# Expert weights in pieces of 4 MB instead of 2 MB, with the order of work around them

## The chip, the core and the metric

The kernel runs on one core of a Trainium2 chip. The metric is the device time of one execution in microseconds. The engines named here are TensorE (PE, with its weight loads as PEld), VectorE (DVE), ScalarE (ACT), GpSimd (POOL) and SyncE (SP), which issues nearly all DMAs; 16 DMA engines move the data between HBM and SBUF.

## The reference, cut to what matters

One decoder block over 256 tokens of width 1024, all in fp32. First a mixer (retention, pooling, gates, an output product) adds to the residual `x`. Then a mixture of experts, which holds most of the bytes: 32 experts, each with a `w_gate_up` of 1024 x 2048 (8 MB) and a `w_down` of 1024 x 1024 (4 MB). Last a gated embedding (PLE) and a norm.

```python
logits = xt @ w_router + b_router;  top_val, top_idx = lax.top_k(logits, 4);  top_w = softmax(top_val)
def expert_block(xblk, e):                       # the tokens that chose expert e
    gu = xblk @ w_gate_up[e] + b_gate_up[e]
    gate, up = minimum(gu[:, :1024], 7), clip(gu[:, 1024:], -7, 7)
    return ((up + 1) * (gate * sigmoid(1.702 * gate))) @ w_down[e] + b_down[e]
x = x + sum over the 4 experts of a token of top_w * expert_block(...)
ple_gate = sigmoid(rms_norm(x, g_ple) @ w_ple_gate)
y = rms_norm(x + ple_gate * (p @ w_ple_proj), g_final)
```

## The kernel before, in words

**The mixer** (until about 270 us) streams its weights in 1 MB chunks, splits each into a high and a low part and multiplies in three products. Its last product, with `w_out`, has four turns (two halves of the contraction by two column halves); DVE adds each result to `x`, PE transposes `x`, and the router product, the logits and the top four follow.

**The experts** come in 16 pairs. The first 64 tokens of each of the two experts of a pair are gathered side by side (128 columns), so one expert's products fill one half of the output partitions and the other expert's the other half. Further tokens of an expert would be done by `more_pairs`, a loop behind a branch on the largest count; with this input no expert has more than 64 tokens and every engine only passes the branch.

**The weights** go through `ring`, 20 units of 8 KB per partition (1 MB each). `UNITS` units make a place; with `UNITS = 2` there are ten places of 2 MB, and a piece is 256 rows of `w_gate_up` (two rows, 16 KB, to a partition) or 512 rows of `w_down` (four rows, 16 KB). A pair has 8 up pieces and 4 down pieces. Pair 0 alone is loaded in 16 single units of 1 MB (`load_fine`), as the mixer leaves them. The class `Ring` fixes for every piece its place and the count of `used` (pieces that PE is through with) at which the place is free; SP waits for that count and issues the load, strictly in order (`load_big`, L511 and L516 for up and down). Piece 0 goes to a late place before the last mixer units, piece 1 behind the logits. From turn 12 on the last place is given up (`retired`): it takes the PLE projection weights and `p`, and the ring goes on with nine places. The last four down pieces may only go to the places in `LAST_DOWN`, and SP waits for each of them until pieces of the down before it are used. The four gate weight loads of PLE (`w_ple_gate`, 2 KB rows) come last.

**A turn on PE** (`pair_turn`): transposes of the slot weights of pair turn-2 (L899), transposes of the activation of pair turn-1 (`act_to_width`, L882; ACT copies them to `actT`), the bias of this pair into four PSUM banks, the scatter of pair turn-2 back to tokens, `gate_up` of this pair (64 matmuls, 128 instructions in the profile), the gather of pair turn+1, and `down` of pair turn-1 (32 matmuls, 64 instructions). All matmuls pass one helper, so L614 is their line. Around `gate_up`, step `c` of 8 needs row block `c` of both experts, so both experts' pieces are waited for at each new pair of pieces and given up together. Behind turn 11 come the rest of the routing, behind turn 12 the output bias (`output_bias`, four matmuls and four adds), behind turn 13 the embedding projection (`project_ple`).

**On DVE**, a turn reads the slot weights, adds the scattered rows to `x`, makes the next one-hot and the slot weights, clamps gate and up out of PSUM (`clamp`, L1526 and L1527), multiplies (`activate`, L1531, then waits for ACT's sigmoid, then L1535) and reads the gathered tokens (`read_gather`, L1522) into `hg`. In turn 1 (`is_first`) all of that stands between `gate_up(0)` and `gate_up(1)`.

**The end**: behind turn 15 PE scatters pair 14, does the down of pair 15, ACT copies its rows, PE scatters them, DVE adds and passes `more_pairs`, PE transposes `x`, and 96 gate products of PLE follow, then the last norm and the store.

Of the kernel before, what the change touches and what calls it, by code (L numbers as in the profile page):

```python
# [12 lines left out]
P = 128  # L13
# [37 lines left out]
UNITS = 2  # L51
# [18 lines left out]
class Ring:  # L70
# [3 lines left out]
    def __init__(self):  # L74
# [5 lines left out]
        for g in range(BIGS):  # L80
# [5 lines left out]
            had[at] += 1  # L86
# [76 lines left out]
def build(nc, t):  # L163
    ctx = ExitStack()
    with ctx:
# [113 lines left out]
        g_final = late[:, D:2 * D]  # L279
        tail_scratch = ring[:, LAST_DOWN[4], 0:D]  # L280
# [17 lines left out]
        hT_hi, ypT_hi, yrT_hi, mT_hi = map(sem, ("hT_hi", "ypT_hi", "yrT_hi", "mT_hi"))  # L298
        pool_projected = sem("pool_projected")
# [25 lines left out]
        fine_loaded = mixer_loaded + [sem(f"fine_loaded{i}") for i in range(MIXER_SLOTS, FINE)]  # L325
        gate_loaded = [sem(f"gate_loaded{i}") for i in range(len(PLE_RAW))]
# [23 lines left out]
        def is_fine(s, pair):  # L350
            return s is first and pair == 0

# [107 lines left out]
        def _(sp):  # L460
# [52 lines left out]
            def load_down(at, m, e):  # L513

                w = t["w_down"][0, bass.ds(e, 1), DOWN_ROWS * P * m:DOWN_ROWS * P * (m + 1), :]
                sp.dma_start(place(at), w.rearrange("e (p j) n -> p (e j n)", j=DOWN_ROWS)).then_inc(loaded[at], 16)  # L516

            def load_big(pair, q, down):
# [4 lines left out]
                if down:  # L523
                    load_down(RING.place[g], q // 2, 2 * pair + q % 2)
# [52 lines left out]
            for q in range(DOWNS):  # L577
                load_big(PAIRS - 1, q, True)

# [16 lines left out]
            more_pairs("sp", sp, body, skipped, before=(used, ALL_USED))  # L596
# [15 lines left out]
        def _(pe):  # L612
# [189 lines left out]

            for turn in range(4):
                half, n = turn // 2, turn % 2
                for which in range(2):
# [13 lines left out]
            pe.wait_ge(x_ready, 2 * TILES)  # L819
            for j in range(2, 4):  # L820
                transpose_bank(x, 4 + j, j, xT_psum)
# [53 lines left out]
            def act_to_width(s, pair):  # L875

                for half in range(2):
                    pe.wait_ge(s.act_ready, 2 * pair + (half + 1 if DOWN_ROWS == 4 else 2))
                    for j in range(4):
                        c = 4 * half + j  # L880
                        start = DOWN_ROWS * P * (c // DOWN_ROWS)
                        last = pe.transpose(ps[:, 6 + half, j * P:(j + 1) * P],  # L882
# [3 lines left out]
            def down(s, pair, bank=4):  # L886

                for c in range(KD):
# [4 lines left out]
                    both(s, pair, down_weights, actT, c, D, bank, c % DOWN_ROWS == DOWN_ROWS - 1)  # L893
# [8 lines left out]
            def scatter(s, pair, actT_read=None):  # L902
# [3 lines left out]
                for i in range(4):  # L906
                    n, tile = i // 2, i % 2
                    if actT_read is not None and n:
                        pe.wait_ge(s.actT_ready, actT_read + i - 2)
# [83 lines left out]
            act_to_width(first, PAIRS - 1)  # L993
# [713 lines left out]
```

## Time and profile before

| | |
|---|---|
| median of 3 runs | 1245.41 us (1245.08 to 1246.34) |
| profiled execution, its span | 1246.63 us, 1244.8 us |
| PE busy, PEld, DVE, ACT | 1152.2 (93%), 595.8, 391.9, 201.1 us |
| mean granted TensorE clock | 0.978 |
| HBM read, mean rate | 455.28 MB, 367 GB/s |
| up pieces, down pieces | 120 and 64 loads of 2048 KB, median 35.6 and 33.6 us to landing |
| chain that ended last | PE 63%, DMA 33%, DVE 2%, ACT 1% |

The profiled execution is one of its own and lies 1.2 us above the median; 1.8 us of it are outside the span. PE's busy share does not say that PE sets the pace: its matmuls are pipelined, and a stretch with a DMA share near 1 is the stream's. "us to landing" counts from the issue, so it holds the time that a load stands in the queue.

### The profile page before, as it was taken

How to read it: one execution, taken by the hardware profiler on the slowest of the kernel's cores; microseconds unless marked ns; L12 is line 12 of the kernel's file. 1: busy time of each engine (PE TensorE's matmuls, PEld its weight loads, DVE VectorE, ACT ScalarE, POOL GpSimd, SP SyncE). 2: the span in 40 equal slices, each digit the busy share in tenths (PEclk: the TensorE clock that was granted, in tenths of full speed). 3: DMA queues.
4: the chain of work that ended last, by engine and by line, in shares of the span. 5: the costliest groups of instructions: out<-in, count | busy, mean ns of one | idle time of the engine just before them, and what ended most of it. 6: DMA issues, size and time to landing. Idle time of an engine off the chain costs nothing.

```text
span 1244.8 us, 12377 instructions
## 1 busy us (share of the span) xinstructions
PE 1152.2 (93%) x5340; PEld 595.8 (48%) x5341; DVE 391.9 (31%) x620; ACT 201.1 (16%) x267; POOL 8.2 (1%) x19
## 2 busy tenths in 40 slices
PE   7999999989899999888898989898989899999887
PEld 5888888873343443334242434333333334343235
DVE  6964755721221321212120303121222222221126
ACT  6354544420000000000000000000000000000024
POOL 0000010000000000000000000000000000000000
PEclk9999999989899999999999999999999989999899
DMA  9855455888899999999999999999999999999970
GB/s 342 306 171 167 128 193 199 337 352 336 331 430 426 428 429 426 429 426 428 428 428 428 429 425 428 429 428 428 425 428 428 424 429 427 427 427 428 401 279 34
DMA packets 56100, 457.16 MB, mean 367 GB/s; under 512 B 5342, under 2 KB 6796, under 8 KB 30252
## 3 DMA queue, kind: packets, MB, share of 16 engines
q1 hardware_dynamic: 54284, 453.29, 88.2%
q10 hardware_dynamic: 1760, 3.06, 0.8%
q8 instruction: 43, 0.70, 0.2%
q14 instruction: 13, 0.11, 0.0%
HBM read 455.28 MB, written 1.05 MB: 367 GB/s over the span
## 4 chain that ended last, share of the span: by engine, by line
PE 63%; DMA 33%; DVE 2%; ACT 1%; issue 0%; SPq 0%; DVEq 0%; POOLq 0%; POOL 0%; ACTq 0%
PE ps L614 61%; DMA ring<-in_w_down 23%; DMA ring<-in_w_gate_up 9%; PE ps L882 1%; PE ps L621 1%; DMA x<-in_x 0%; PE ps L899 0%; DVE B L1522 0%; ACT B L1192 0%; SPq L516 0%; DVE over_xn L1313 0%; DVE ring L1568 0%; DVE B L1535 0%; DVE x L1450 0%; DVE B L1531 0%
## 5 line engine op out<-in xcount | busy, mean ns | idle before, releaser
L614 PE MATMUL ps<-ring,B 128*64 128x512 f32 (+1 forms) x3120 | 694.9, 600 | 59.0 <-DMA ring<-in_w_gate_up 36.7
L614 PEld LDWEIGHTS ps<-ring,B 128*64 128x64 f32 (+1 forms) x3120 | 239.1, 140 | 500.7 <-issue 498.0
L1526 DVE TENSOR_SCALAR B<-ps 128x1024 f32<-128x1024 f32 x16 | 19.6, 1225 | 456.7 <-PE ps L614 456.7
L614 PE MATMUL ps<-w_split,over_BhT 128*128 128x512 f32 x480 | 152.5, 394 | 2.7 <-DVE w_split L1305 2.7
L1305 DVE TENSOR_TENSOR w_split<-ring,w_split 128x1024 fp32r<-128x1024 f32 x88 | 105.7, 1223 | 69.2 <-ACT w_split L1069 67.3
L1183 ACT ACTIVATE B<-B 128x1024 f32<-128x1024 f32 x16 | 16.9, 1056 | 632.5 <-DVE B L1531 632.5
L1069 ACT CAST w_split<-ring 128x1024 fp32r<-128x1024 f32 x88 | 91.1, 1055 | 102.4 <-PE ps L614 102.0
L614 PEld LDWEIGHTS ps<-w_split,over_BhT 128*128 128x128 f32 x480 | 90.3, 190 | 21.5 <-issue 3.1
L614 PE MATMUL ps<-w_split,over_xn 128*128 128x512 f32 x256 | 100.1, 391 | 0.0
L614 PEld LDWEIGHTS ps<-const,xn 128*128 128x128 f32 x512 | 63.6, 202 | 13.2 <-issue 13.2
L614 PE MATMUL ps<-const,xn 128*128 128x128 f32 x512 | 66.6, 290 | 0.5 <-DVE const L1503 0.5
L1546 DVE TENSOR_TENSOR x<-x,ps 128x512 f32<-128x512 f32 x64 | 44.0, 688 | 66.0 <-PE ps L614 66.0
L614 PE MATMUL ps<-B,const 128*128 128x512 f32 x128 | 60.6, 617 | 1.2 <-ACT B L1192 1.2
L614 PE MATMUL ps<-w_split,over_B 128*128 128x512 f32 x224 | 61.6, 390 | 0.0
L1192 ACT COPY B<-ps 128x1024 f32<-128x1024 f32 x16 | 16.2, 1012 | 229.3 <-PE ps L614 229.3
L614 PEld LDWEIGHTS ps<-w_split,over_xn 128*128 128x128 f32 x256 | 48.3, 189 | 10.2
L1539 DVE COPY const<-ps 128x256 f32<-128x256 f32 x16 | 6.8, 425 | 139.7 <-PE ps L899 139.7
L614 PEld LDWEIGHTS ps<-w_split,over_B 128*128 128x128 f32 x224 | 41.8, 188 | 8.5
L614 PEld LDWEIGHTS ps<-B,const 128*128 128x128 f32 x128 | 23.6, 195 | 31.4 <-issue 31.3
L1535 DVE TENSOR_TENSOR B<-B 128x512 f32<-128x512 f32 x32 | 22.2, 692 | 19.6 <-ACT B L1183 19.1
L1522 DVE TENSOR_TENSOR B<-ps,vecs 128x512 f32<-128x512 f32 x32 | 22.1, 691 | 6.4 <-PE ps L614 5.4
L882 PE MATMUL ps<-const,B 128*128 128x128 f32 x128 | 19.6, 301 | 4.5 <-DVE B L1522 4.5
(151 smaller groups left out, 458.6 us busy)
## 6 DMA issues: line engine op xcount, KB each, us to landing
ring<-in_w_gate_up SPq DMA_DIRECT2D x120, 2048.0 KB, 35.6
ring<-in_w_down SPq DMA_DIRECT2D x64, 2048.0 KB, 33.6
ring<-in_w_in SPq DMA_DIRECT2D x28, 1024.0 KB, 5.4
ring<-in_w_gate_up SPq DMA_DIRECT2D x16, 1024.0 KB, 9.2
ring<-in_w_branch SPq DMA_DIRECT2D x8, 1024.0 KB, 7.0
ring<-in_w_out SPq DMA_DIRECT2D x4, 1024.0 KB, 5.0
ring<-in_w_ple_gate SPq DMA_DIRECT2D x4, 1024.0 KB, 14.9
const<-in_const ACTq DMA_DIRECT2D x1, 1592.0 KB, 9.2
```

Of the source, the lines that this page charges most:

```text
L614: return pe.matmul(out, lhsT, rhs, start=start, stop=stop, skip_group_check=True)
L621: last = pe.transpose(ps[:, bank, kk * SEQ + i * P:kk * SEQ + (i + 1) * P], src[:, i, c * P:(c + 1) * P], ident)
L882: last = pe.transpose(ps[:, 6 + half, j * P:(j + 1) * P], gate[:, start + c % DOWN_ROWS:start + DOWN_ROWS * P:DOWN_ROWS], ident)
L1069: nc.scalar.copy(split_of(p)[:, 0, :], piece_of(p)).then_inc(hi_ready, 1)
L1183: nc.scalar.activation(gate, gate, ACT.Sigmoid, scale=ALPHA).then_inc(s.sig_ready, 1)
L1192: nc.scalar.copy(slot_rows, two_banks(bank)).then_inc(s.os_ready, 1)
L1305: post(ve.tensor_tensor(lo, piece_of(p), hi.bitcast(F32), ALU.subtract), lo_ready)
L1522: step(ve.tensor_tensor(hg[:, 4 * b:4 * b + 4, :], bank_cols(6 + b, 4), across(g, P), ALU.mult), s.hg_ready)
L1526: step(ve.tensor_scalar(gate, two_banks(0), LIMIT, None, ALU.min))
L1535: step(ve.tensor_tensor(gate[:, columns], up[:, columns], gate[:, columns], ALU.mult), s.act_ready)
L1539: step(ve.tensor_copy(scatterT, ps[:, 3, 0:SEQ]), s.st_ready)
L1546: step(ve.tensor_tensor(z, z, ps[:, SUM_BANKS[i], :], ALU.add), s.acc_done)
```

## The change

- `UNITS = 4`: five places of 4 MB. An up piece is 512 rows (four rows, 32 KB, to a partition), a down piece all 1024 rows (eight rows, 32 KB). A pair has 4 up and 2 down pieces; a down needs both of its pieces at its first step. The one late place (units 16 to 19) is loaded behind the logits.
- The last down (pair 15) is loaded in four halves of 2 MB with semaphores of their own, first rows of both experts first, once the gate_up of turn 15 has left its two places, and behind SP's pass of `more_pairs`.
- `xn` is stored by blocks, so that the gather reads 128 consecutive columns; the gather is told of by halves, and DVE reads each half when it is there.
- `act_to_width` of pair turn-1 goes from the start of the turn to behind `gate_up`, into banks 4 and 5; `clamp` waits for it.
- In turn 0 DVE makes the one-hot in one instruction, and reads the gather of pair 1 before the second half of the activation; PE goes from gather 1 straight to the bias.
- The last turn of the `w_out` product goes by token tile, and so do the adds and transposes behind it.
- At the end, `more_pairs` is passed before the last down; the slot weights of pair 15 are made behind it; ACT and DVE copy one half of the last rows each; the first four gate pieces are split before that; transposes of `x` go two by two behind the adds.

```diff
-UNITS = 2
+UNITS = 4
...
-            had[at] += 1
+            had[at] += not last
...
         def down_ready(eng, s, pair, h, c):
-            if c % DOWN_ROWS == 0:
+            if is_last_down(s, pair, True):
+                if c % 4 == 0:
+                    eng.wait_ge(last_loaded[2 * (c // 4) + h], 16)
+            elif c % DOWN_ROWS == 0:
                 chunk_ready(eng, s, pair, 2 * (c // DOWN_ROWS) + h, True)
...
-            for q in range(DOWNS):
-                load_big(PAIRS - 1, q, True)
...
-            more_pairs("sp", sp, body, skipped, before=(used, ALL_USED))
+            more_pairs("sp", sp, body, skipped, before=(used, ALL_USED - DOWNS))
+            for half in range(2):
+                for q in range(DOWNS):
+                    g = chunk_number(PAIRS - 1, q, True)
+                    if not half:
+                        sp.wait_ge(used, RING.free_at[g])
+                    w = t["w_down"][0, N_EXPERTS - 2 + q, :, :].rearrange("(p j) n -> p j n", j=DOWN_ROWS)
+                    to = place(RING.place[g])[:, 4 * half * D:4 * (half + 1) * D].rearrange("p (j n) -> p j n", j=4)
+                    sp.dma_start(to, w[:, 4 * half:4 * half + 4, :]).then_inc(last_loaded[2 * half + q], 16)
...
+            def finish_by_tile(half, n):
+                pieces = [(2 * half + which, PARTS * OUT + 6 + which) for which in range(2)]
+                for part, piece in pieces:
+                    pe.wait_ge(mT_ready, part + 1)
+                    pe.wait_ge(lo_ready, piece + 1)
+                    last = products(piece, part, 0, mergedT_parts, 2 * n)
+                last.then_inc(out_first_tile, 1)
+                for part, piece in pieces:
+                    products(piece, part, 1, mergedT_parts, 2 * n).then_inc(piece_used, 1)
...
             def gather(s, pair):
                 pe.wait_ge(s.onehot_ready, pair + 1)
-                for c in range(KD // 2):
-                    for i in range(TILES):
-                        for b in range(2):
+                for b in range(2):
+                    for c in range(KD // 2):
+                        for i in range(TILES):
                             k = 4 * b + c
                             last = mm(ps[:, 6 + b, c * P:(c + 1) * P],
-                                      xn[:, i, UP_ROWS * P * (k // UP_ROWS) + k % UP_ROWS:UP_ROWS * P * (k // UP_ROWS + 1):UP_ROWS],
+                                      xn[:, i, k * P:(k + 1) * P],
                                       onehot[:, i, :], i == 0, i == TILES - 1)
-                last.then_inc(s.gathered, 1)
+                    last.then_inc(s.gathered, 1)
...
             def pair_turn(turn, is_first=False, is_last=False):
+                pe.wait_ge(first.up_read, turn)
                 if not is_first:
-                    pe.wait_ge(first.up_read, turn)
                     scatter_weights(first, turn - 2)
-                pe.wait_ge(first.hg_ready, 2 * turn + 2)
-                act_to_width(first, turn - 1)
-                pe.wait_ge(first.up_read, turn)
                 up_bias(first, turn, range(0, 3))
                 if not is_first:
                     pe.wait_ge(first.st_ready, turn - 1)
                 up_bias(first, turn, range(3, 4))
                 if not is_first:
-                    scatter(first, turn - 2, 2 * turn - 1)
+                    pe.wait_ge(first.hg_ready, 2 * turn + 2)
+                    scatter(first, turn - 2)
                 gate_up(first, turn)
-                if is_first:
-                    pe.wait_ge(first.actT_ready, 2 * turn)
-                else:
+                if not is_first:
                     pe.wait_ge(first.acc_done, 4 * turn - 4)
+                act_to_width(first, turn - 1)
                 if not is_last:
                     gather(first, turn + 1)
+                pe.wait_ge(first.actT_ready, 2 * turn)
                 down(first, turn - 1)
...
             scatter_weights(first, PAIRS - 2)
-            act_to_width(first, PAIRS - 1)
-            scatter(first, PAIRS - 2, 2 * PAIRS - 1)
-            scatter_weights(first, PAIRS - 1)
-            down(first, PAIRS - 1, 0)
-            pe.wait_ge(first.acc_done, 4 * (PAIRS - 1))
-            scatter(first, PAIRS - 1)
+            scatter(first, PAIRS - 2)
+            act_to_width(first, PAIRS - 1, 1)
...
             more_pairs("pe", pe, body, skipped)
+            scatter_weights(first, PAIRS - 1)
+            down(first, PAIRS - 1, 0, last_actT.rearrange("p (k s) -> p k s", k=KD))
...
+            for n in range(2):
+                pe.wait_ge(first.acc_done, 4 * (PAIRS - 1) + 2 * n + 2)
+                for j in (2 * n, 2 * n + 1):
+                    transpose_bank(x, j, j, xT_psum)
...
             more_pairs("act", e, body, skipped)
+            e.wait_ge(used, ALL_USED - DOWNS)
+            split_hi(PARTS * PLE_BLOCK + PARTS)
             e.wait_ge(used, ALL_USED)
-            split_hi(PARTS * PLE_BLOCK + PARTS)
+            nc.scalar.copy(slot_rows[:, 0:N], ps[:, 0, :]).then_inc(first.os_ready, 1)
...
             def clamp(s, pair):
                 dve.wait_ge(s.chunk_used, used_up(s, pair))
+                if s is first and pair:
+                    dve.wait_ge(s.act_xposed, 2 * pair)
...
-            make_onehot(first, (0, 1))
+            mark_first_slots()
...
-            activate(first, 0)
+            add_and_gate()
             read_gather(first, 1)
+            finish_activation(first, 0)
...
+            make_weighted(first, (N_EXPERTS - 2, N_EXPERTS - 1))
+            read_weights(first, PAIRS - 1)
+            split_lo(PARTS * PLE_BLOCK + PARTS)
+            dve.wait_ge(used, ALL_USED)
+            step(ve.tensor_copy(slot_rows[:, N:], ps[:, 1, :]), last_rows)
+            accumulate(first, PAIRS - 1)
```

## Rows read from the trace of the kernel before

**Rows 1.** Stretches: us, busy us (count) by engine, PEclk, DMA share, GB/s.

```profile
600.00:900.00 300.00, 272.12 (x1254) 112.26 (x1252) 60.18 (x110) 15.23 (x20) 0.00 (x0) 0.98 1.01 428
1199.00:1204.00 5.00, 5.00 (x26) 2.04 (x24) 0.00 (x0) 0.00 (x0) 0.00 (x0) 1.00 1.05 387
```

**Rows 2.** PE's waits: line, releaser, total us, times, longest us.

```profile
PE ps L614 <- DMA ring<-in_w_gate_up: 36.7, 18, 2.7
PE ps L614 <- DMA ring<-in_w_down: 21.4, 13, 2.8
```

**Rows 3.** PE in order of time, turn 3: start, us, instructions.

```profile
421.31 0.44 PE L899 MATMUL ps<-const 128*128 128x128 f32 x2
421.59 1.12 PE L882 MATMUL ps<-const,B 128*128 128x128 f32 x8
422.64 1.20 PE L614 MATMUL ps<-bias_split,sel 64*128 64x512 f32 x4
...
427.40 27.69 PE L614 MATMUL ps<-ring,B 128*64 128x512 f32 x128
455.01 4.04 PE L614 MATMUL ps<-const,xn 128*128 128x128 f32 x32
458.98 13.95 PE L614 MATMUL ps<-ring,B 128*64 128x512 f32 x64
```

**Rows 4.** Stretches around turn 1, columns as in group 1.

```profile
277.00:286.00 9.00, 8.15 (x45) 5.10 (x46) 2.13 (x6) 0.00 (x0) 0.00 (x0) 0.87 0.00 0
320.00:330.00 10.00, 10.00 (x32) 3.40 (x33) 0.00 (x0) 0.31 (x1) 0.00 (x0) 0.65 0.63 265
330.00:340.00 10.00, 10.00 (x50) 3.29 (x48) 0.00 (x0) 0.00 (x0) 0.00 (x0) 1.00 0.78 293
```

**Rows 5.** PE in order of time, start of turn 1; idle time in brackets.

```profile
317.71 1.98 PE L882 MATMUL ps<-const,B 128*128 128x128 f32 x8 [4.49 <-DVE B L1522]
...
321.62 8.90 PE L614 MATMUL ps<-ring,B 128*64 128x512 f32 x28
```

**Rows 6.** DVE in order of time behind gate_up(0).

```profile
312.36 1.23 DVE L1531 SCALAR_TENSOR_TENSOR B<-B 128x1024 f32<-128x1024 f32 x1
...
316.23 1.42 DVE L1522 TENSOR_TENSOR B<-ps,vecs 128x512 f32<-128x512 f32 x2
```

**Rows 7.** Four pieces, each alone: issued at 285.3, 1065.3, 1088.5, 1184.6.

```profile
DMA to landing us min/median/max: 8.7/8.7/8.7
...
DMA to landing us min/median/max: 37.0/37.0/37.0
...
DMA to landing us min/median/max: 18.6/18.6/18.6
...
DMA to landing us min/median/max: 8.2/8.2/8.2
```

**Rows 8.** PE in order of time: the output bias and the embedding projection.

```profile
1004.89 3.70 PE L614 MATMUL ps<-late,const 32*128 32x512 f32 x8
1009.44 0.48 PE L899 MATMUL ps<-const 128*128 128x128 f32 x2 [0.85 <-DVE x L1575]
...
1064.88 0.66 PE L920 MATMUL ps<-const,ring 128*128 128x128 f32 x4
...
1075.32 0.44 PE L899 MATMUL ps<-const 128*128 128x128 f32 x2 [1.58 <-DVE ring L1568]
```

**Rows 9.** The chain that ended last, in order of time: start, us, what.

```profile
1204.96 1.02 ACT B L1192
...
1206.12 3.69 PE ps L614 x8
...
1210.62 0.55 DVEq L441
...
1214.67 22.07 PE ps L614 x96
```

**Rows 10.** PE in order of time: the second half of pair 14's down.

```profile
1175.79 8.78 PE L614 MATMUL ps<-ring,B 128*64 128x512 f32 x32 [2.68 <-DMA ring<-in_w_down]
```

More of the change, by code:

```diff
@@ L279, in build @@
         g_final = late[:, D:2 * D]
+        last_actT = ring[:, P_UNIT, 0:D]
         tail_scratch = ring[:, LAST_DOWN[4], 0:D]
@@ L325, in build @@
         fine_loaded = mixer_loaded + [sem(f"fine_loaded{i}") for i in range(MIXER_SLOTS, FINE)]
+        last_loaded = [sem(f"last_loaded{i}") for i in range(2 * DOWNS)]
+        last_rows = sem("last_rows")
         gate_loaded = [sem(f"gate_loaded{i}") for i in range(len(PLE_RAW))]
@@ L351, in is_fine, with is_last_down @@
             return s is first and pair == 0
+        def is_last_down(s, pair, down):
+            return s is first and down and pair == PAIRS - 1
         def chunk_number(pair, q, down):
@@ L523, in load_big @@
                 if down:
-                    load_down(RING.place[g], q // 2, 2 * pair + q % 2)
+                    load_down(RING.place[g], q // 2, 2 * pair + q % 2, last_loaded[q] if pair == PAIRS - 1 else None)
                 else:
@@ L818, in _ @@
                 transpose_bank(x, 4 + j, j, xT_psum)
-            pe.wait_ge(x_ready, 2 * TILES)
-            for j in range(2, 4):
-                transpose_bank(x, 4 + j, j, xT_psum)
+            for i in range(TILES):
+                pe.wait_ge(x_ready, TILES + i + 1)
+                for j in range(2, 4):
+                    for kk in range(2):
+                        c = 2 * j + kk
+                        last = pe.transpose(ps[:, 4 + j, kk * SEQ + i * P:kk * SEQ + (i + 1) * P], x[:, i, c * P:(c + 1) * P], ident)
+                    if i == TILES - 1:
+                        last.then_inc(xT_psum, 1)
             pe.wait_ge(router_loaded, 32)
@@ L881, in act_to_width, with down @@
                         start = DOWN_ROWS * P * (c // DOWN_ROWS)
-                        last = pe.transpose(ps[:, 6 + half, j * P:(j + 1) * P],
+                        last = pe.transpose(ps[:, bank + half, j * P:(j + 1) * P],
                                             gate[:, start + c % DOWN_ROWS:start + DOWN_ROWS * P:DOWN_ROWS], ident)
                     last.then_inc(s.act_xposed, 1)
-            def down(s, pair, bank=4):
+            def down(s, pair, bank=4, lhsT=actT):
                 for c in range(KD):
@@ L892, in down @@
                         down_ready(pe, s, pair, h, c)
-                    both(s, pair, down_weights, actT, c, D, bank, c % DOWN_ROWS == DOWN_ROWS - 1)
+                    both(s, pair, down_weights, lhsT, c, D, bank, c % DOWN_ROWS == DOWN_ROWS - 1)
             def scatter_weights(s, pair):
@@ L900, in scatter_weights, with scatter @@
                 last.then_inc(s.swt_done, 1)
-            def scatter(s, pair, actT_read=None):
+            def scatter(s, pair):
                 pe.wait_ge(s.st_ready, pair + 1)
@@ L1006, in body @@
                 scatter_weights(more, j)
-                act_to_width(more, j)
+                act_to_width(more, j, 6)
                 down(more, j)
@@ L1012, in skipped @@
             def skipped():
-                for s, n in ((more.gathered, 1), (more.chunk_used, PER_TURN), (more.swt_done, 1),
+                for s, n in ((more.gathered, 2), (more.chunk_used, PER_TURN), (more.swt_done, 1),
                              (more.act_xposed, 2), (more.scattered, 4)):
@@ L1017, in _ @@
             more_pairs("pe", pe, body, skipped)
-            pe.wait_ge(x_ready, 2 * TILES + 4)
-            for j in range(4):
-                transpose_bank(x, j, j, xT_psum)
+            scatter_weights(first, PAIRS - 1)
+            down(first, PAIRS - 1, 0, last_actT.rearrange("p (k s) -> p k s", k=KD))
+            pe.wait_ge(first.acc_done, 4 * (PAIRS - 1))
+            pe.wait_ge(first.st_ready, PAIRS)
+            for i in range(4):
+                n, tile = i // 2, i % 2
+                if n:
+                    pe.wait_ge(last_rows, 1)
+                else:
+                    pe.wait_ge(first.os_ready, PAIRS)
+                mm(ps[:, SUM_BANKS[i], :], scatterT[:, tile * P:(tile + 1) * P],
+                   slot_rows[:, n * N:(n + 1) * N], True, True).then_inc(first.scattered, 1)
+            for n in range(2):
+                pe.wait_ge(first.acc_done, 4 * (PAIRS - 1) + 2 * n + 2)
+                for j in (2 * n, 2 * n + 1):
+                    transpose_bank(x, j, j, xT_psum)
             project(PLE_BLOCK, tail_parts, 4, lambda part: (hT_ready, KD + 2 + 2 * part + 2))
@@ L1206, in _ @@
                     nc.scalar.copy(pT, bank_cols(3, 2)).then_inc(pT_ready, 1)
-            read_actT(first, PAIRS - 1)
-            read_down(first, PAIRS - 1, 0)
+            for half in range(2):
+                e.wait_ge(first.act_xposed, 2 * PAIRS - 1 + half)
+                nc.scalar.copy(last_actT[:, half * N:(half + 1) * N], ps[:, 1 + half, :]).then_inc(first.actT_ready, 1)
             def body(j, ex, low):
-                e.wait_ge(first.scattered, 4 * PAIRS)
+                e.wait_ge(first.scattered, 4 * (PAIRS - 1))
                 sigmoid(more, j)
-                read_actT(more, j)
+                read_actT(more, j, 6)
                 read_down(more, j)
```

48 lines of the change are left out of this document (30 added, 18 removed).

## The prediction, before the changed kernel ran

> **What bounds the kernel now.** I read the stretches first, then PE's waits, then PE's order of time inside one turn, then the chain at the end. From 600 to 900 us the DMA share is 1.01 at 428 GB/s while PE is busy for 272 of 300 us [rows 1]. A turn (one pair of experts) moves 25.17 MB, which at 428 GB/s is 58.8 us. PE's own work in a turn runs from 421.31 to 472.93 us, 51.6 us, when nothing holds it [rows 3]. So the expert stretch is bound by the weight stream and PE waits for it, 36.7 and 21.4 us in total [rows 2]. The reader is to see that an edit on PE is worth nothing there unless it lets the stream start earlier or keeps it from stopping. The stream stops twice early, because the ring is full and PE has not freed a place: 277 to 286 us at 0 GB/s, and around 330 us, where the share is 0.63 and 0.78 in two stretches of 10 us [rows 4]. From then until the last pieces it runs without a hole. The end is a chain: last pieces, last down, output scatter, the branch over the extra pairs, 96 gate products from 1214.67 us [rows 9], about 8 us of norms and store. So the time is the stream's start, its holes, its rate, and what follows its last piece.
>
> **Part 1: rate, -6.3 us.** A 2 MB piece has 16 KB to a partition. The gate weights have 2 KB rows and move at 387 GB/s, the pieces at 428 [rows 1]. That is 2.71 against 2.45 us for 1 MiB; each of the 16 DMA engines moves 32 rows in one case, 4 in the other, so a row costs 0.26 / 28 = 9.3 ns beyond its bytes. With 32 KB rows an engine has 8 rows less in every 4 MB: 0.074 us of about 9.8. About 85 of the 92 pieces pass after the early holes: -6.3 us. Bounds: no gain, 0, if a long row is cut up again; -8 if all pieces and the single completion count a little more. I take the line through the two rows.
>
> The Trainium skill (DMA: Bandwidth & Descriptors, section Anatomy of one DMA) fits a lone DMA as about 2.0 us plus its bytes at 436 GB/s; by it half as many pieces would save 2 us for each of 85, some 170 us. A lone piece here does take 8.7 and 8.2 us [rows 7], but in the stream the next lands 4.9 us later (2.097 MB at 428 GB/s), so the trace does not agree for a full queue.
>
> **Part 2: the early stretch, -4.5 us.** The last product by token tile, transposes by tile, one compare instead of four and a gather told of by halves bring gate_up(0) forward by about 2 us (one 0.7 us add with its transposes, 0.4 us of compares, 0.85 us of the wait for the first half), to about 279.4 us. A 4 MB place needs four units, so it comes free every 6.9 us (two of eight steps of 27.69 / 8 [rows 3]): 286.3, 293.2, 300.1, 307.1 us. Each load takes 9.8, so from 286 us the stream stands only for the first of them, as it does now; both kernels have 20 MB landed before it and 20 MB more by about 329 us. The difference is the second hole. Now PE reaches turn 1 through the whole activation and idles 4.49 us [rows 5]. After, the gather's result is read before the sigmoid comes back, and the act transposes wait until gate_up(1) is through: PE needs gather 4.04 and bias 1.20 [rows 3], and DVE, which ends its product 4.2 us after gate_up(0) and needs half of 1.42 for the first half [rows 6], is ready at 4.9. gate_up(1) starts 5.3 us after gate_up(0), frees its first two places near 326 us, and the next piece comes under way 3.5 us later, at 329.6: a hole of half a microsecond and a ramp, 1.4 in all, in place of 3.7 + 2.2 = 5.9 [rows 4]. Bounds: -6 without a ramp, 0 if gate_up(1) starts as late as now. The ring's early extra piece of 245 us goes, and 4 MB come after the logits instead: same bytes before 281 us, cost nothing. The first gains have no other value, since the stream decides later.
>
> **Part 3: what five and then four places do, +11.5 us.** With five places PE holds two (both experts of half a gate_up, or a whole down) and three fill, so the next pair of pieces never waits. When place 4 is retired for the embeddings, as its turn comes in turn 12, four are left, two in use and two filling. A pair of pieces takes 19.6 us to move. From the landing of a pair PE needs 14.1 us (13.95, or 27.69 / 2 = 13.85, with 0.1 to start), and a load into an empty queue comes under way 3.3 to 3.8 us after its issue (8.2 and 8.7 less 4.9 [rows 7]); 17.6 is under 19.6, so in a plain turn the stream just holds. Two turns have more PE work between down and gate_up: the output bias, 1004.89 to 1009.44, 4.5 us, and the embedding projection, 1064.88 to 1075.32, 10.4 us [rows 8]. Follow the second. The down pieces of pair 12 land at L; PE ends them at L + 14.1, the projection at 24.5, weights, bias and scatter (0.44, 1.20, 3.70, [rows 3], 5.05 as they overlap) at 29.55, and the first half of gate_up(14) at 43.4. Only then may the down pieces of pair 13 be issued; they move from 46.9, and the stream, which had two pairs left, ran dry at 39.2: a hole of 7.7 us. The same sum with 4.5 gives 41.0, a hole of 1.8. PE now idles over 4 us ahead of those groups, and in this trace a 2.68 us wait is followed by 8.78 us for 32 matmuls [rows 10] that are half of 13.95 [rows 3]; around the early wait the granted clock was 0.65, between its two levels of 1.2 and 2.4 GHz [rows 4]. One such loss of 1.7 falls into each loop in about half the cases. I take 8.5 + 3. Bounds: 0, if the places come free early enough after all, and 20 (two losses of the 4.5 us kind in each). The kernel of now has no hole there: the piece issued at 1065.3 landed 37.0 later, at 1102.3, and the next was issued at 1088.5 [rows 7], some 10 us in time.
>
> **Part 4: a down that waits for all of itself, +5.2 us.** The down of pair 14 now goes on in halves: after the last landing, 1175.7 us, PE needs 8.78 [rows 10]. With 8 rows to a piece both pieces must have landed before the first matmul, so 14.1 stand behind that landing.
>
> **Part 5: the tail, +0.5 us.** From the end of that down now: 1184.57 to 1244.8, 60.2 us. After: slot rows copied (1.02), scatter 3.69 [rows 9], the last add, the branch over the extra pairs on DVE (1.5 us from 1210.62 [rows 9]), now ahead of make_weighted (1.4) and its transposes (0.4): the last down starts 9.1 us on. Its halves have landed by then (19.6 us behind the landing of pair 14, where that down ends at 14.1), so its two-step load hides nothing more; it takes 13.95. Then half copies on two engines 0.7, scatter 3.7, one add 0.75, four transposes and the first split parts 1.5: products start 6.65 us behind the down, against 9.7 now (1204.96 to 1214.67); 22.07 and 8.05 stay. Together 59.8, -0.4; PE's 2.7 us idle ahead of the last down may cost 1.7 of clock, half of the time +0.9. Block-ordered xn and the gather's consecutive columns: 4.04 us for 32 is already the pace of the contiguous transposes, 0; bounds -0.5 and +0.5 a turn, hidden under the stream. act transposes with step 8 instead of 4: 0 to +1 a turn, hidden ahead of a down that waits.
>
> **Sum.** -6.3 - 4.5 + 11.5 + 5.2 + 0.5 = +6.4. The profiled execution took 1246.6 us, 1.2 above the median of 1245.4; its span of 1244.8 goes to 1251.2, the median to 1251.8. I say 1252.
>
> **Rivals.** (A) The stream does not run dry in the four-place turns: then -5.1 and 1240.3. For it: now the same steps leave no hole; against it: the first half of gate_up stands between the step and the next issue. It decides from where the holes together are under 6 us. (B) The clock: 4 to 5 us of idle in each of some four groups of the four-place stage, after which this trace once lost about 4.5 us (eight transposes in 1.98 for 1.12, the first 28 matmuls in 8.90 for 6.06, the bias between slow as well [rows 3, 5]); 1.7 to 3.4 more in each loop, +6 to +12: 1258 to 1264. Until turn 11 the same idle costs nothing. (C) Long rows bring nothing: +6.3, 1258. (D) Each DMA brings a cost of its own that merging removes, 3.5 us for 85 pieces, 950: the spacing of 4.9 us excludes it but for 0.01. (The Trainium skill's fit, told under part 1, would be such a cost.)
>
> **How the numbers follow.** Forecast 0.44 (its own range 1246 to 1257), A 0.2, B 0.2, C 0.15, D 0.01. Under 0.2%, 2.5 us, counts as no change. A is faster nearly always; the lower edge of the forecast with a part of A is no change: faster 0.2, same 0.15, slower 0.65. The range takes in A's 1240 and most of B: 1240 to 1263.
>
> **What would show it.** Right: 430 to 432 GB/s and one PE wait of 4 to 5 us a turn up to turn 11; holes of about 3 and 8 us behind the output bias and the embedding projection; some 14 us from the last landing of pair 14 to the end of its down; 6 to 7 us from the last down to the first product. Wrong: a stream without holes after 1000 us, a rate of 428 or less, or more of them every turn.

## The result, and the profile after

The changed kernel takes 1260.44 us (median of 4 runs, 1256.29 to 1261.15); the ratio to before is 1.0113 [1.009, 1.0135]. That is 15.0 us slower, 1.1%. The forecast was 1252, 6.4 us slower: the sign and the range hold, the size does not. The profiled execution has a span of 1258.6 us (before 1244.8), a mean clock of 0.964 (0.978), and 363 GB/s read on the mean (367).

Stretches of the changed kernel, columns as in [rows 1]; the first four answer to [rows 1, 4]:

```profile
600.00:900.00 300.00, 273.43 (x1260) 111.31 (x1258) 60.16 (x110) 15.71 (x20) 0.00 (x0) 0.95 1.00 431
277.00:286.00 9.00, 9.00 (x50) 4.68 (x50) 2.13 (x6) 0.00 (x0) 0.00 (x0) 0.95 0.41 175
320.00:330.00 10.00, 10.00 (x48) 3.30 (x46) 0.00 (x0) 0.00 (x0) 0.00 (x0) 1.00 0.95 393
330.00:340.00 10.00, 10.00 (x48) 3.16 (x44) 0.00 (x0) 0.00 (x0) 0.00 (x0) 1.00 0.99 424
1000.00:1140.00 140.00, 129.09 (x548) 52.06 (x545) 30.42 (x54) 7.78 (x10) 0.00 (x0) 0.94 0.89 375
1092.00:1100.00 8.00, 8.00 (x40) 2.73 (x38) 0.00 (x0) 0.00 (x0) 0.00 (x0) 1.00 0.01 2
```

The stretch of the four places, 1000 to 1140 us, in the kernel before:

```profile
1000.00:1140.00 140.00, 135.96 (x600) 55.86 (x598) 34.04 (x61) 8.86 (x12) 0.00 (x0) 0.98 1.01 428
```

The reader is to see three things. The stream itself is faster, 431 against 428 GB/s. The early hole around 330 us is gone. But from 1000 to 1140 us it carries 375 GB/s: against its own 431 that is 56 / 431 of 140 us, 18.2 us lost, 8 of them at 2 GB/s while PE is busy all the time. There the stream waits for PE and not PE for the stream. The landings say the same. Pieces land 9.715 us apart, and a landing that comes later than that is called late here. The down of pair 12, behind the output bias, lands 4.7 us late (1043.0), that of pair 13, behind the embedding projection, 9.5 (1111.7). Three others between 1000 and 1140 us are 0.9 to 1.5 late.

PE's waits (line, releaser, total us, times, longest) answer to [rows 2]: 57.3 and 14.5 us in place of 36.7 and 21.4, fewer and longer.

```profile
PE ps L629 <- DMA ring<-in_w_gate_up: 57.3, 14, 6.6
PE ps L629 <- DMA ring<-in_w_down: 14.5, 5, 4.1
```

PE in order of time in turn 3, answering to [rows 3]: the one wait of 5 us a turn that was forecast, and behind it a half of `gate_up` that takes 15.65 where 13.95 is the pace. This turn still has five places, and the loss costs nothing.

```profile
419.12 13.95 PE L629 MATMUL ps<-ring,B 128*64 128x512 f32 x64
438.17 15.65 PE L629 MATMUL ps<-ring,B 128*64 128x512 f32 x64 [5.09 <-DMA ring<-in_w_gate_up]
```

PE around the output bias and the embedding projection, answering to [rows 8]:

```profile
988.49 15.36 PE L629 MATMUL ps<-ring,B 128*64 128x512 f32 x64 [4.07 <-DMA ring<-in_w_down]
1003.78 3.70 PE L629 MATMUL ps<-late,const 32*128 32x512 f32 x8
1008.33 0.64 PE L933 MATMUL ps<-const 128*128 128x128 f32 x2 [0.85 <-DVE x L1637]
1008.89 2.07 PE L629 MATMUL ps<-bias_split,sel 64*128 64x512 f32 x4
1010.90 5.85 PE L629 MATMUL ps<-B,const 128*128 128x512 f32 x8
1016.68 27.69 PE L629 MATMUL ps<-ring,B 128*64 128x512 f32 x128
...
1052.86 15.60 PE L629 MATMUL ps<-ring,B 128*64 128x512 f32 x64 [3.83 <-DMA ring<-in_w_down]
...
1080.47 5.20 PE L629 MATMUL ps<-B,const 128*128 128x512 f32 x8
1085.60 27.69 PE L629 MATMUL ps<-ring,B 128*64 128x512 f32 x128
...
1121.53 15.40 PE L629 MATMUL ps<-ring,B 128*64 128x512 f32 x64 [3.57 <-DMA ring<-in_w_down]
```

The loads that SP issues in that time (start, us, line):

```profile
1030.66 0.80 SPq L526 DMA_DIRECT2D ring<-in_w_down  x2
...
1099.58 0.80 SPq L526 DMA_DIRECT2D ring<-in_w_down  x2
```

The two fences are read together. `gate_up(14)` starts at 1085.60; 13.85 us of it are its first half, and at 1099.58, when that half's two places are given up, SP issues the down of pair 13. From 1092 to 1100.5 the stream has nothing to carry. The same at 1016.68 and 1030.66, with a smaller hole.

PE at the end, answering to [rows 9, 10]:

```profile
1161.93 15.68 PE L629 MATMUL ps<-ring,B 128*64 128x512 f32 x64 [5.47 <-DMA ring<-in_w_gate_up]
1177.54 1.16 PE L916 MATMUL ps<-const,B 128*128 128x128 f32 x8
1181.39 15.65 PE L629 MATMUL ps<-ring,B 128*64 128x512 f32 x64 [2.69 <-DMA ring<-in_w_down]
...
1205.72 0.44 PE L933 MATMUL ps<-const 128*128 128x128 f32 x2 [2.86 <-DVE const L1568]
1206.09 15.65 PE L629 MATMUL ps<-ring 128*64 128x512 f32 x64
...
1228.49 22.05 PE L629 MATMUL ps<-w_split,over 128*128 128x512 f32 x96 [0.33 <-DVE over L1359]
```

From 1000 us on each wait of PE of 2.69 us or more has slow matmuls behind it. One such start, by itself:

```profile
1052.90:1056.20 3.30, 3.30 (x8) 1.04 (x10) 0.91 (x2) 0.00 (x0) 0.00 (x0) 0.50 0.99 427
```

The granted clock is 0.50, the 1.2 GHz level, after 3.83 us of idle. The Trainium skill (TensorE: Matmul & The Clock Gate, section HAM oscillation) describes a loop whose DMA waits of 3 to 5 us put every next step at the lower clock, without exception. The waits of 3.57, 3.83 and 4.07 us here agree, with 15.40, 15.60 and 15.36 us behind them. Behind 2.69 us both are seen: 15.65 here, and in e1 (below) a half at its full pace of 7.09.

### The profile page after: what moved, and what is told of

It is laid out like the page before. It is cut to its first block, busy times and chain, and to the rows that moved or that the text cites. A ratio compares the mean times of both kernels' runs of the same rounds, so it can differ in the third digit from the quotient of the medians.

```text
span 1258.6 us, 12249 instructions
## 1 busy us (share of the span) xinstructions
PE 1157.1 (92%) x5342; PEld 593.9 (47%) x5343; DVE 392.5 (31%) x618; ACT 203.6 (16%) x267; POOL 7.9 (1%) x19
## 4 chain that ended last, share of the span: by engine, by line
PE 70%; DMA 27%; DVE 2%; ACT 0%; issue 0%; SPq 0%; DVEq 0%; POOLq 0%; POOL 0%; ACTq 0%
PE ps L629 68%; DMA ring<-in_w_gate_up 19%; DMA ring<-in_w_down 8%; PE ps L916 1%; PE ps L636 1%; DMA x<-in_x 0%; PE ps L933 0%; ACT B L1235 0%; DVE over_xn L1359 0%; DVE ring L1630 0%; DVE const L1568 0%; DVE B L1587 0%; DVE B L1584 0%; DVE B L1583 0%; DVE w_split L1351 0%
## 5 line engine op out<-in xcount | busy, mean ns | idle before, releaser
L629 PE MATMUL ps<-ring,B 128*64 128x512 f32 (+1 forms) x3056 | 688.0, 608 | 72.2 <-DMA ring<-in_w_gate_up 57.3
L1583 DVE TENSOR_SCALAR B<-ps 128x1024 f32<-128x1024 f32 x16 | 19.6, 1225 | 494.8 <-PE ps L916 468.6
L1231 ACT COPY B<-ps 128x512 f32<-128x512 f32 x30 | 16.1, 588 | 582.5 <-PE ps L916 582.5
L629 PE MATMUL ps<-const,xn 128*128 128x128 f32 x512 | 61.6, 279 | 0.5 <-DVE const L1561 0.5
L629 PEld LDWEIGHTS ps<-const,xn 128*128 128x128 f32 x512 | 60.1, 196 | 1.6 <-issue 0.8
L629 PEld LDWEIGHTS ps<-w_split,over_xn 128*128 128x128 f32 x256 | 48.6, 190 | 10.3
L629 PEld LDWEIGHTS ps<-B,const 128*128 128x128 f32 x128 | 24.4, 201 | 32.4 <-issue 31.3
L1226 ACT ACTIVATE B<-B 128x1024 f32<-128x1024 f32 x16 | 16.9, 1056 | 90.0 <-DVE B L1587 90.0
L629 PE MATMUL ps<-ring 128*64 128x512 f32 (+2 forms) x144 | 28.7, 466 | 0.0
## 6 DMA issues: line engine op xcount, KB each, us to landing
ring<-in_w_down SPq DMA_DIRECT2D x4, 2048.0 KB, 15.3
```

The source lines that it names most:

```text
L629: return pe.matmul(out, lhsT, rhs, start=start, stop=stop, skip_group_check=True)
L1226: nc.scalar.activation(gate, gate, ACT.Sigmoid, scale=ALPHA).then_inc(s.sig_ready, 1)
L1231: nc.scalar.copy(B[1][:, D + half * N:D + (half + 1) * N], ps[:, bank + half, :]).then_inc(s.actT_ready, 1)
L1583: step(ve.tensor_scalar(gate, two_banks(0), LIMIT, None, ALU.min))
```

## The experiments

Times are medians; where two are compared, one of the changed kernel's four runs (1256.29) makes the ratios differ by about a microsecond less than the medians.

**Is it the pieces or the order?** e1 keeps the new order and goes back to 2 MB; e2 keeps the old order and takes 4 MB.

```diff
e1, against the changed kernel:
-UNITS = 4
+UNITS = 2
-            had[at] += not last
+            had[at] += 1
...
+            for q in range(DOWNS):
+                load_big(PAIRS - 1, q, True)
e2, against the kernel before:
-UNITS = 2
+UNITS = 4
```

> The changed kernel with UNITS = 2: ten places of 2 MB, the last four down pieces loaded whole as before; all of the new order (first turns, tiles, gather, tail) stays. Theory (places: the 4 MB pieces leave the ring too few places behind the two long PE steps, and the new order is worth some 5 us early): no hole behind 1000 us, rate 428 GB/s, second early hole gone, 1240 to 1242 us. Rival (order: the new place of the act transposes and of the last slot weights costs the time): 1250 or more.

> The kernel before with UNITS = 4 alone: five places of 4 MB, old first turns and old tail. Theory (places): both holes of the changed kernel and the early one as well, 1260 to 1266 us. Rival (order): about 1239, the better rate alone.

e1: 1237.42 (1235.84 to 1240.28), ratio 0.9941 [0.9927, 0.9955], faster than both kernels and 2.6 us below the theory's 1240. e2: 1267.43 (1267.35 to 1270.51), 1.019 [1.0173, 1.0207], worse than both, and 1.4 above what the theory gave. So the loss is the piece size's, and the new order is a gain: its worth at 2 MB is 8.0 us.

Stretches of e1: no hole in the late stretch, and a shorter early one.

```profile
277.00:286.00 9.00, 9.00 (x48) 4.70 (x48) 2.13 (x6) 0.00 (x0) 0.00 (x0) 0.92 0.21 55
1000.00:1140.00 140.00, 136.48 (x608) 53.86 (x608) 33.99 (x61) 7.66 (x10) 0.00 (x0) 0.99 1.01 427
```

PE in e1: the second half of pair 14's down starts at 1166.80, 9.0 us ahead of [rows 10].

```profile
1166.80 7.09 PE L619 MATMUL ps<-ring,B 128*64 128x512 f32 x32 [2.69 <-DMA ring<-in_w_down]
```

Stretches of e2: a second early hole longer than that of [rows 4], and the late one.

```profile
333.00:341.00 8.00, 8.00 (x40) 2.63 (x38) 0.00 (x0) 0.00 (x0) 0.00 (x0) 1.00 0.17 45
1104.00:1110.00 6.00, 6.00 (x30) 2.01 (x28) 0.00 (x0) 0.00 (x0) 0.00 (x0) 1.00 0.00 0
```

PE in e2, the gather of a turn:

```profile
464.73 7.73 PE L614 MATMUL ps<-const,xn 128*128 128x128 f32 x32
```

With four rows to a piece the old gather reads every fourth column of `xn`, and takes 7.73 us for 4.04 [rows 3]; in the changed kernel, from consecutive columns, it takes 3.74. The 3.7 us more than before stand ahead of `gate_up(1)` and go into the second early hole; the theory had not counted them.

**Which step makes the holes?** e3 moves the output bias to turn 5, where there are five places. e4 keeps five places to the end. e5 keeps the four places and has no long step behind them. e4 doesn't load the embeddings: its projection takes the same steps on `x` and `g_final`; e5 leaves the projection out.

```diff
e3 and e5:
-ROUTE_TURN, BIAS_TURN, EMBED_TURN = 11, 12, 13
+ROUTE_TURN, BIAS_TURN, EMBED_TURN = 4, 5, 13
e4:
-            if self.retired is None and g >= (EMBED_TURN - 2) * PER_TURN and free[0][1] == PLACES - 1:
-                self.retired = (g, free.pop(0)[0])
e5 also:
-                if turn == EMBED_TURN:
-                    project_ple(turn)
```

> The changed kernel with the rest of the routing and the output bias behind turns 4 and 5, where the ring still has five places, and not behind 11 and 12. Theory (places): the holes of 1.4 and 4.7 us around 1010 to 1035 us go and none comes at turn 5; 1253 to 1255 us. Rival (clock: PE's loss of clock in long waits is what costs): the same PE work is done, within 1 us of 1260.

> The changed kernel with five places to the end: the embeddings are not loaded, and the projection behind turn 13 takes the same PE, ACT and DVE steps on other data (x and g_final), so its result is not the reference's; 1.3 MB are not moved (3 us). Theory (places): no hole behind either long step though both stay; 3 + 15 us less, 1241 to 1246. Rival (clock, or the long PE steps in themselves): 1255 or more.

> The changed kernel with the output bias behind turn 5 and the embedding projection left out on PE, ACT and DVE (the embeddings are loaded, the tail reads the raw weights in their place, so the output is not the reference's). The ring still falls to four places. Theory (four places hurt only behind a long PE step): no hole behind 1000 us, landings 9.7 us apart, 9 us below the kernel with the early bias alone (1253.5): 1243 to 1246. Rival (four places lose in every plain turn): holes of 1 us or more in turns 13 to 15 stay, 1248 or more.

e3: 1253.47 (1250.78 to 1255.22), 1.0066 [1.0048, 1.0083]. e4: 1240.9 (1239.54 to 1241.86), 0.9968 [0.9955, 0.9981]. e5: 1244.3 (1241.99 to 1250.9), 0.9994 [0.998, 1.0008]. The late stretch in each of the three, e3 first:

```profile
1000.00:1140.00 140.00, 126.37 (x562) 51.70 (x560) 31.27 (x57) 7.78 (x10) 0.00 (x0) 0.98 0.94 399
```

then e4:

```profile
1000.00:1140.00 140.00, 135.03 (x597) 53.05 (x595) 34.01 (x61) 7.14 (x10) 0.00 (x0) 0.98 1.00 428
```

and e5:

```profile
1000.00:1140.00 140.00, 126.02 (x574) 52.01 (x572) 28.50 (x53) 7.29 (x9) 0.00 (x0) 0.96 1.00 422
```

By the same sum as above the losses are 18.2 us in the changed kernel, 10.4 in e3, 1.0 in e4, 2.9 in e5. So the bias's hole is worth 6 to 8 us (7.0 by the medians 1260.44 and 1253.47, 5.9 by the ratios, 7.8 by this sum), and what is left in e3 lies behind the projection. Without the retired place neither step costs the stream anything. With the hole the wait goes, and with the wait the slow down: in e4 PE waits 0.8 us at most ahead of the downs of pairs 11 to 13, and they take 13.95 us, as here that of pair 13:

```profile
1105.60 13.95 PE L623 MATMUL ps<-ring,B 128*64 128x512 f32 x64
```

So e4 shows that the fifth place is worth both, but does not tell places from clock; e6 does. e5's median is where its theory had it, but not all of the theory holds: one landing (1119.3) is 2.8 us late with no long step before it. That execution, at 1247.21, lies 2.9 above the median. e7 asks the same question over more turns.

**What is the clock worth?** e6 puts fp32 matmuls of no use into PE's waits from turn 12 on.

```diff
+FILL = {12: 4, 13: 4, 14: 3, 15: 2}
+            def keep_warm(n, bank):
+                pe.wait_ge(late_loaded, 32)
+                for _ in range(n):
+                    mm(ps[:, bank, :], ident, g_final[:, 0:N], True, True)
...
+                if turn in FILL:
+                    keep_warm(FILL[turn], 4)
                 down(first, turn - 1)
...
+            keep_warm(3, 6)
             scatter_weights(first, PAIRS - 1)
```

> The changed kernel with 2 to 5 idle matmuls of 0.89 us on PE in its waits from turn 12 on (ahead of the down of turns 12 to 15, ahead of the second half of gate_up(15), ahead of the last slot weights); they fill less than the waits of 2.7 to 5.5 us. Theory (the clock adds to the holes): the downs of turns 12 to 15 take 13.95 and not 15.4 to 15.7, the hole at 1100 us shrinks by 1.7, the end comes 5 to 7 us earlier: 1253 to 1255. Rival (places alone): within 2 us of 1260.

e6: 1255.23 (1254.44 to 1256.09), 1.0079 [1.0063, 1.0095], 5.2 us less (4.2 by the ratios), 0.2 above what was expected. PE in e6 around the bias, the projection and the next down:

```profile
988.26 13.95 PE L630 MATMUL ps<-ring,B 128*64 128x512 f32 x64 [0.58 <-DMA ring<-in_w_down]
...
1008.44 5.06 PE L630 MATMUL ps<-B,const 128*128 128x512 f32 x8
...
1050.85 13.95 PE L630 MATMUL ps<-ring,B 128*64 128x512 f32 x64 [0.18 <-DMA ring<-in_w_down]
...
1075.53 1.63 PE L630 MATMUL ps<-bias_split,sel 64*128 64x512 f32 x4
1077.09 4.87 PE L630 MATMUL ps<-B,const 128*128 128x512 f32 x8
...
1117.99 13.95 PE L630 MATMUL ps<-ring,B 128*64 128x512 f32 x64 [1.17 <-DMA ring<-in_w_down]
```

Every down from turn 12 on is back at 13.95, so the idle wait was the cause of the slow ones. From the landing of pair 11's down to SP's issue of pair 12's, with the output bias between them, there are 39.3 us in e6 and 42.3 in the changed kernel; from landing to landing 52.9 for 54.7. Bias and scatter behind the two long steps stay slow (5.06 and 4.87 for 3.70 in the scatters): the idle ahead of them is DVE's and ACT's, and had no filler. Around the projection the same two stretches, from pair 12's down to pair 13's, are 45.2 for 46.9 and 57.4 for 59.0 us, near the 1.7 less that was expected. (The landing is 8.9 us late for 9.5; the rest of the gain does not show there, since in the changed kernel a landing ahead of the hole, at 1063.3, was itself 0.9 late.)

**Does a plain turn hold with four places?** e7 retires the place already in turn 5, so that seven and a half more turns run with four.

```diff
-ROUTE_TURN, BIAS_TURN, EMBED_TURN = 11, 12, 13
+ROUTE_TURN, BIAS_TURN, EMBED_TURN = 3, 4, 6
```

> The changed kernel with routing, bias and embedding behind turns 3, 4 and 6: the ring has four places for some ten turns and not for four, the one long step with four places is the projection. Theory (a plain turn holds with four): one hole of 8 to 10 us near 700 us, 1252 to 1256, as with the early bias alone. Rival (each plain turn with four places loses 1 us or more): 1260 or more.

e7: 1263.49 (1261.42 to 1265.7), 1.0147 [1.013, 1.0165]. My theory fell. Three turns in e7, and PE in one of them:

```profile
820.00:1000.00 180.00, 162.00 (x738) 66.04 (x738) 36.10 (x66) 9.43 (x12) 0.00 (x0) 0.94 0.99 421
```

```profile
845.01 13.95 PE L629 MATMUL ps<-ring,B 128*64 128x512 f32 x64 [0.95 <-DMA ring<-in_w_gate_up]
864.46 16.85 PE L629 MATMUL ps<-ring,B 128*64 128x512 f32 x64 [5.49 <-DMA ring<-in_w_gate_up]
```

10 of 431 GB/s over 180 us are 4.2 us, 1.4 a turn. A wait of 5.4 to 5.5 us comes in each of these turns, and the half behind it takes 16.0 to 16.9 us. That is 2.0 to 2.9 us of clock, as much as or more than the 2.0 between 17.6 and 19.6 that the prediction counted as slack. Two other plain turns of e7, with halves of 15.3, lose 0.5 us or nothing. So the loss goes with the slow matmuls; that they alone make it is not shown, as no run filled these waits and the late landing of e5 follows a half of 15.43. Of e7's 10.0 us above e3 about 1 is another thing: its ring turns differently, and the last down waits for its second pieces.

**What is the down of pair 14 worth?** e9 loads it in halves too.

```diff
-            if is_last_down(s, pair, True):
+            if s is first and pair >= PAIRS - 2:
...
+            load_halves(PAIRS - 2)
```

> The changed kernel, but the two down pieces of pair 14 are loaded in four halves of 2 MB, first rows of both experts first. Theory: the changed kernel pays for the whole down of pair 14 with a 2.69 us wait of PE and a down of 15.65 instead of 13.95 us behind it. With halves the first half has landed some 9.8 us earlier, PE does not wait, and the down takes 13.95: 4.4 us less, 1256 (1255 to 1257). It is not the 6.9 us that stand between the two kernels behind the last landing, because in the changed kernel PE reaches that down late by itself, from the slow second half of gate_up(15). Rival: everything behind the last landing comes from the whole piece, 6.9 less, 1253.5. Other rival: the halves bring nothing, since PE's own order behind gate_up(15) sets the end, 1259 or more.

e9: 1255.83 (1255.41 to 1257.59), 1.009 [1.0073, 1.0106], 4.6 us less, as expected (by the ratios 2.9, with intervals that overlap; so the trace has to tell). PE in e9: no wait for the DMA ahead of that down, and 13.95 us for it. From the start of the second half of `gate_up(15)` (1160.67) to the end of that down there are 31.3 us, in the changed kernel 35.1: the halves are worth 3.8 us.

```profile
1178.03 13.95 PE L635 MATMUL ps<-ring,B 128*64 128x512 f32 x64 [0.72 <-ACT B L1237]
```

**What is PE's wait ahead of the last down?** The trace names DVE's slot weights (L1568). e8 is e1 with these made earlier, in columns of their own.

```diff
-                    last = pe.transpose(ps[:, 3, i * P:(i + 1) * P], weighted[:, i, :], ident)
+                    last = pe.transpose(ps[:, 3, i * P:(i + 1) * P], source[:, i, :], ident)
...
+            make_weighted(first, (N_EXPERTS - 2, N_EXPERTS - 1), to=last_weighted)
```

> 2 MB pieces in the new order (1237.4), with the slot weights of pair 15 made on DVE into columns of their own ahead of the branch over the extra pairs, so that PE's 2.8 us wait ahead of the last down goes. Theory (that wait and the clock lost in it are the tail's excess of 1 us over the 60.2 of before): 2.5 to 4.5 us less, 1233 to 1235. Rival (the last pieces land at 1187.9, 5 us after the last down starts, and bound it): 1237.

e8: 1236.39 (1235.77 to 1238.03), 0.9929 [0.9915, 0.9943]: the best version, but only a microsecond from e1, so this theory fell as well. The rival's time, 1237, is near, but not for its reason: the last down runs through in 15.46 us without a wait for its pieces. PE in e8:

```profile
1179.45 1.12 PE L908 MATMUL ps<-const,B 128*128 128x128 f32 x8
1183.33 0.58 PE L925 MATMUL ps<-const 128*128 128x128 f32 x2 [2.77 <-issue]
```

The wait is still 2.77 us, and nothing that the profile shows ends it. What stands there in PE's own program is its pass over the extra pairs; that it is this is by exclusion, no run took the pass away. DVE's slot weights, named in the changed kernel and in e1, were only the last to come, by less than 0.1 us (2.86 and 2.80 for 2.77).

**Do the repairs add up?** e10 takes e3, e9 and matmuls in three waits; e11 is e10 without the last three of these.

```diff
e10, against e9:
+ROUTE_TURN, BIAS_TURN, EMBED_TURN = 4, 5, 13
+FILL = {14: 3}
...
+            keep_warm(3, 6)
             scatter_weights(first, PAIRS - 1)
e11, against e10:
-            keep_warm(3, 6)
```

> The changed kernel with three repairs at once, still in pieces of 4 MB: the early output bias of e3, the down of pair 14 in halves, and matmuls of no use in three of the waits that are left (3 before the down of pair 13, 5 before the second half of gate_up(15), 3 before the last slot weights). Theory: the terms add up. From e3's 1253.5: 4.3 less for the halves (2.6 of wait and 1.7 of clock), 1.7 less for the second half of gate_up(15), 1.7 less for the last down, and 0.6 less for the hole behind the embedding projection: 1245 (1243 to 1247), no better than the kernel before, since the hole of some 7 us behind the projection stays. Rival: the repairs hide one another, because the stream's hole decides when gate_up(15) may start: 1248 or more.

> e10 without its last three matmuls of no use. In e10's trace they stand behind PE's own 2.77 us pass over the extra pairs, so they fill no wait: they take 4.33 us themselves, at the lower clock, and the last down behind them gains 1.7. Theory: without them the slot weights follow 4.3 us earlier and the last down takes 15.65 again, 2.6 less than e10's 1249.4: 1246.8 (1245.5 to 1248), inside what e10 was to show. Rival: something else holds the end, and the time stays at 1249 or more.

e10: 1249.39 (1248.5 to 1251.18), 1.0034 [1.0024, 1.0045]. e11: 1247.96 (1246.37 to 1251.68), 1.0022 [1.0013, 1.0032]. e10 missed; e11 is at the edge. PE in e10 ahead of the last down:

```profile
1193.83 4.50 PE L636 MATMUL ps<-late,const 128*128 128x512 f32 x6 [2.77 <-issue]
...
1198.48 13.95 PE L636 MATMUL ps<-ring 128*64 128x512 f32 x64
```

and in e11:

```profile
1193.13 0.64 PE L949 MATMUL ps<-const 128*128 128x128 f32 x2 [2.96 <-DVE const L1587]
1193.70 15.36 PE L636 MATMUL ps<-ring 128*64 128x512 f32 x64
```

In e10 these fillers stand behind PE's own pass, take 4.33 us and save 1.4 to 1.7 in the last down (in e6 already they took 2.65). From the end of pair 14's down to the end of the last one there are 27.2 us in e10 and 24.7 in e11, so they cost 2.5, near the 2.6 expected. The medians differ by 1.4, with intervals that overlap.

Their 4.33 us are most of e10's miss. Against e3 its span is 2.9 us shorter and not 8.3: the down of pair 14 ends 5.4 earlier for the 6.0 that the halves and the second half of `gate_up(15)` were to bring, the last down gains its 1.7, the fillers take 4.3, and the 0.6 behind the projection do not come (the last pieces of pair 14 land at 1174.96, in e3 at 1174.85). e10's time is in its rival's range, but the repairs do not hide one another. The projection's hole stays: 399 GB/s from 1000 to 1140 us in both, as in e3. So 4 MB pieces in four places stay slower than before even with all that, by 0.2%.

## Why the prediction missed, step by step

The profiled spans differ by 13.8 us where the sum gave 6.4 (the medians by 15.0, since the kernel before was profiled 1.2 us above its median). Terms as forecast and as measured:

| | forecast | measured |
|---|---|---|
| 1 rate | -6.3 | -6.4: landings 9.715 us apart, two of 2 MB 9.790, times 85 |
| 2 early stretch | -4.5 | -4.3: the same 24 MB landed at 339.8 for 344.1 |
| 3 holes | +11.5 | +16.3: what PE does behind the last landing of pair 14 starts 5.6 later (1181.39 for 1175.79), and parts 1 and 2 had brought 10.7 |
| 4 down of pair 14 | +5.2 | +6.9: 15.65 us from that start to the down's end, 8.78 before |
| 5 tail | +0.5 | +1.3: 61.57 us from there to the end, 60.25 before |

**Parts 1 and 2** were right in size. In part 2 the "20 MB more by about 329 us" are 16 in both kernels by the landings, which changes nothing in the sum. Part 2 hides that 4 MB places cost half of the order's gain: in e1 the same order brings 9.0 us by [rows 10].

**Part 3 is the step that failed**, in the price of the clock: "One such loss of 1.7 falls into each loop in about half the cases. I take 8.5 + 3." The mechanism was right, and so were place and order of the holes. But the time that the sum gives PE from the landing of one pair's down to the issue of the next one's was too short in both loops: 42.3 us around the bias where the sum has 37.5 (its 43.4 with a step of 4.5 for one of 10.4), 46.9 around the projection where it has 43.4. Of these 4.8 and 3.5 us 4.6 and 3.3 are matmuls behind idle waits. Around the bias the down takes 15.36 for 13.95, slot weights and bias 2.71 for 1.64, the scatter 5.85 for 3.70 [rows 3]; around the projection it is 15.60, a bias of 1.33 for 1.20, and 5.20. So the loops, 48.6 us for five loads in an unbroken stream, lose 6.1 and 10.4 us for the 3 and 8.5 that were forecast. With the downs back at their pace (e6) they lose 4.3 and 8.9, and the scatters are still slow there.

The sum itself put a wait of 4 us into each loop, so the loss was to be counted in each, and once more where DVE and ACT hold PE between short groups. The kernel before shows that in this very place, where the prediction took the pace of turn 3:

```profile
1011.55 2.07 PE L614 MATMUL ps<-bias_split,sel 64*128 64x512 f32 x4
1013.56 5.16 PE L614 MATMUL ps<-B,const 128*128 128x512 f32 x8
```

The sentence that a plain turn just holds fell too (e7), but the two loops make 16.5 us by themselves, so it has no part that shows in this miss.

**Part 4** had the right cause, and its surplus of 1.7 is the clock once more. But not all of 6.9 is the whole piece's: halves give back 3.8 by the trace, 4.6 by the median (e9), because PE itself reaches that down late, behind a slow half of `gate_up(15)`.

**Part 5** counted half of 1.7 for the last down; it took all of it (15.65). DVE's pass and slot weights, named as what sets that start, come no later than PE's own wait (e8). That the consecutive columns cost nothing against before was right, and beside the point: with `UNITS = 4` they avoid 4.0 us a gather (7.73 in e2, 3.74 here).

**The rivals.** B (the clock, 1258 to 1264) is what came, with 0.2 of the chance. Of the span's miss of 7.4 us 4.8 lie in part 3, 1.7 in part 4 and 0.8 in part 5. The 1.7 and the 0.8 are the clock in two downs. The 4.8 are, within 0.2, the 3.1 around the bias and the 1.9 around the projection, each less than what the slow matmuls took there. Filling the waits gives 5.2 us back (e6, 4.5 by the spans). A fell with 2 GB/s at 1092 to 1100 us, C with 431 GB/s, D with the spacing of 9.715. The fit that part 1 takes from the Trainium skill (DMA: Bandwidth & Descriptors, section Anatomy of one DMA) is given there for DMAs that GpSimd issues; the loads here are SP's, so it was no measure for D.

## What to carry to other kernels

Count the places of a ring and not its bytes. Here, with two places in use and two filling, a plain turn lost 1.4 us (e7), and steps of 4.5 and 10.4 us of PE between two loads cost the stream 6 and 10; with five places neither did. Larger pieces brought 6.4 us by their rate and still cost 23 net (e1 against the changed kernel). When a sum puts PE to wait for 3 to 5 us in a loop that the stream depends on, add the clock's loss to that loop every time.

## What the runs showed of the hardware that was not expected

- fp32 columns read four apart cost PE 7.73 us for 32 products, two apart 4.04, side by side 3.74. It is the weight load that reads them: 329 ns each in e2, 197 before and 192 in the changed kernel. The Trainium skill (SBUF — State Buffer, section Door 1: The DMA port swizzle) says that each access which crosses to a new 16-byte line pays; four fp32 are 16 bytes, and here the trace agrees.
- PE's pass over a branch that is not taken, with its register load, is the likely 2.77 us of e8; by exclusion, as told there.
- In nearly every kernel one landing in about 235 us comes late, mostly by 0.6 to 1.7 us: in e9 by 1.6, 1.6 and 1.5 at 350.4, 585.0 and 819.6 us, say. Their cause is open, as is that of the landing at 1132.7 in the changed kernel, 1.5 late.
